# adaLN with the weights as the stationary operand, norms split between VectorE and GpSimd, and scan gates made per group of tiles

### Which function is being tuned?

```python
mod_x = jnp.einsum('bd,de->be', jax.nn.silu(c), w_ada[l]) + b_ada[l]
sh1, sc1, g1, sh2, sc2, g2 = jnp.split(mod_x[:, None, :], 6, axis=-1)
...
hx = x * (1 + sc1) + sh1
px = jnp.einsum('bld,dn->bln', hx, w_in[l])
ya = gmlp_mix(...)   # v: _normalize per head of 128, times ln_g, then a 128x128 mix over tokens, times gelu(u)
hb, o_pre, _ = mlstm_branch(...)  # conv + silu on q, k; log_i, log_f = log_sigmoid; scan in both directions
y = head_norm(concat([ya, hb]), norm_g)     # _normalize per head of 128
y = concat([y[..., :512], y[..., 512:] * sigmoid(o_pre)])
x = layer_norm(ALPHA * x + g1 * (y @ w_out), ...)
x = layer_norm(ALPHA * x + g2 * conv_ffn(x * (1 + sc2) + sh2), ...)
# in the scan, over a stretch of tokens with gates li, lf:
#   C <- exp(sum lf) * C + sum_s exp(li_s + sum of lf after s) * k_s v_s^T
```

### What does the change do?

Four things. adaLN: silu(c) is now the moving operand (2 columns) and blocks of w_ada the stationary one, so the columns come out with channels on partitions, without a copied row and transposes; the four blocks have four buffers and head the DMA queue, ahead of the constants and of the context; the later groups' input buffers shift by one. Gates: each group of a latent segment makes its own gate weights during the group before it, and the weights run to the end of the group instead of the segment, so the state is decayed once per group. Norm of v: VectorE subtracts the mean and multiplies by the gain right after the moments, GpSimd multiplies by rstd. Head norm of h: VectorE subtracts the mean and multiplies by the output gate, GpSimd multiplies by rstd.

```diff
+BLOCKS = [(sl, g, 1) for sl, g in GROUPS[:NG]]
+NB = len(BLOCKS)
...
+B_LAST = [max(n for n in range(NG) if BLOCK_OF[n] == b) for b in range(NB)]
+B_NT = [sum(GT[n] for n in range(NG) if BLOCK_OF[n] == b) for b in range(NB)]
...
     def sp_prog(sp):
+        sp.dma_start(out=cT[:], in_=cT_d).then_inc(s_cT, 16)
+        sp.dma_start(out=b_adaT[:], in_=b_ada_d).then_inc(s_cT, 16)
+        for blk in range(4):
+            sp.dma_start(out=wa[blk], in_=w_ada_d[:, blk * 512:(blk + 1) * 512].rearrange("(k p) n -> p k n", p=128)).then_inc(s_wa[blk], 16)
         sp.dma_start(out=cst[:], in_=cst_d).then_inc(s_cst, 16)
...
-            if n >= 2:
+            if n >= 3:
                 sp.wait_ge(s_mdl, n - 1)
-            sp.dma_start(out=xg[n % 2][:, :, 0:W], ...).then_inc(s_xg[n % 2], 16)
...
+            sp.dma_start(out=xg[(n - 1) % 2][:, :, 0:W], ...).then_inc(s_xg[(n - 1) % 2], 16)
+
+        for n in range(2):
+            sp.dma_start(out=xg[0][:, :, n * CTX:(n + 1) * CTX], in_=xs_d[n].rearrange("(k p) n -> p k n", p=128)).then_inc(s_xc, 16)
...
     def pe_prog(pe):
...
-            for k in range(8):
-                mm = pe.matmul(PB[b][0:2, :], lhsT=siluc[:, k, :], rhs=wa[b][:, k, :], start=(k == 0), stop=(k == 7))
-            mm.then_inc(s_adaps, 1)
-            pe.wait_ge(s_modrow, blk + 1)
+            pe.wait_ge(s_wa[blk], 16)
             if blk >= 2:
                 pe.wait_ge(s_mod, blk - 1)
             for j in range(4):
-                mm = pe.transpose(PB[2 + b][:, j * 2:j * 2 + 2], modrow[0:2, j * 128:(j + 1) * 128], ident[0:2, 0:2])
+                for k in range(8):
+                    mm = pe.matmul(PB[2 + b][:, j * 2:j * 2 + 2], lhsT=wa[blk][:, k, j * 128:(j + 1) * 128], rhs=siluc[:, k, :], start=(k == 0), stop=(k == 7))
             mm.then_inc(s_adat, 1)
...
-        def slot_gates(sl):
+        def slot_gates(b):
+            sl, g0, _ = BLOCKS[b]
+            if b:
+                pe.wait_ge(s_gw, b)
+            if g0 == 0:
+                for h in range(4):
...
-            pe.wait_ge(s_mdl, max(n for n in range(NG) if GROUPS[n][0] == sl) + 1)
-            for i in range(nt):
+            pe.wait_ge(s_mdl, B_LAST[b] + 1)
+            for i in range(B_NT[b]):
+                c0 = (4 * g0 + i) * 128
                 for k in range(8):
-                    mm = pe.matmul(PB[7][:, 32 + i * 8:40 + i * 8], lhsT=hTs[sl % 2][:, k, i * 128:(i + 1) * 128], rhs=wgb[:, sl, k, :], start=(k == 0), stop=(k == 7))
+                    mm = pe.matmul(PB[7][:, 32 + i * 8:40 + i * 8], lhsT=hTs[sl % 2][:, k, c0:c0 + 128], rhs=wgb[:, sl, k, :], start=(k == 0), stop=(k == 7))
             mm.then_inc(s_eps, 1)
...
-                if h == 1 and n in G_LAST and sl < 4:
-                    slot_gates(sl + 1)
+                if h == 1 and n in B_LAST and n < NG - 1:
+                    slot_gates(BLOCK_OF[n] + 1)
...
-            if n in G_LAST and sl < 4:
-                slot_sums(sl + 1)
+            if n in B_LAST and n < NG - 1:
+                slot_sums(BLOCK_OF[n] + 1)
...
     def act_prog(act):
...
-        def slot_weights(sl):
+        def slot_weights(b):
+            nt = B_NT[b]
+            act.wait_ge(s_gg, b + 1)
+            if b >= 2:
+                n = B_LAST[b - 2]
                 act.wait_ge(s_kw, GT0[n] + GT[n])
                 act.wait_ge(s_stt, 2 * n + 2)
-            act.activation(out=g_w[sl % 2][:, 0:nt, :], in_=g_li[:, 0:nt, :], func=AF.Exp)
-            act.activation(out=g_dec[sl % 2], in_=PB[7][:, 224:228], func=AF.Exp, scale=-1.0).then_inc(s_gw, 1)
+            act.activation(out=g_w[b % 2][:, 0:nt, :], in_=g_li[:, 0:nt, :], func=AF.Exp)
+            act.activation(out=g_dec[b % 2], in_=PB[7][:, 224:228], func=AF.Exp, scale=-1.0).then_inc(s_gw, 1)
...
     def dve_prog(dve):
...
-                        ins = dve.scalar_tensor_tensor(out=S[:, h, :], in0=S[:, h, :], scalar=g_dec[sl % 2][:, h:h + 1] if g == 0 else 1.0, in1=P, op0=ALU.mult, op1=ALU.add)
+                        ins = dve.scalar_tensor_tensor(out=S[:, h, :], in0=S[:, h, :], scalar=g_dec[BLOCK_OF[n] % 2][:, h:h + 1] if g == BLOCKS[BLOCK_OF[n]][1] else 1.0, in1=P, op0=ALU.mult, op1=ALU.add)
...
-        def v_norm(i):
+        def v_center(i):
...
-            dve.wait_ge(s_rsg, i + 1)
+            dve.wait_ge(s_mvg, i + 1)
             for g in range(4):
-                ins = dve.tensor_scalar(out=z[:, g * 128:(g + 1) * 128], in0=z[:, g * 128:(g + 1) * 128],
-                                        scalar1=mv[:, r + g, 0:1], scalar2=rstd[:, r + g:r + g + 1], op0=ALU.subtract, op1=ALU.mult)
+                ins = dve.scalar_tensor_tensor(out=z[:, g * 128:(g + 1) * 128], in0=z[:, g * 128:(g + 1) * 128],
+                                               scalar=mv[:, r + g, 0:1], in1=lng[:, g * 128:(g + 1) * 128], op0=ALU.subtract, op1=ALU.mult)
...
-        def h_norm(c):
-            dve.wait_ge(s_hrs, c + 1)
+        def h_center(c):
+            dve.wait_ge(s_hmv, c + 1)
+            dve.wait_ge(s_ogin[c % 2], 16 * (c // 2 + 1))
             for h in range(4):
-                t, n = Hq[c % 2][:, h * 128:(h + 1) * 128], 4 * (c % 2) + h
-                ins = dve.tensor_scalar(out=t, in0=t, scalar1=mv[:, n, 0:1], scalar2=rstd[:, n:n + 1], op0=ALU.subtract, op1=ALU.mult)
+                t = Hq[c % 2][:, h * 128:(h + 1) * 128]
+                ins = dve.scalar_tensor_tensor(out=t, in0=t, scalar=mv[:, 4 * (c % 2) + h, 0:1], in1=og_in[c % 2][:, h * 128:(h + 1) * 128], op0=ALU.subtract, op1=ALU.mult)
...
     def pool_prog(pool):
...
-        def v_gain(i):
+        def v_scale(i):
             pool.wait_ge(s_gvn, i + 1)
...
-            pool.tensor_tensor(out=vn[i % 2], in0=gv[i % 2], in1=lng[:], op=ALU.mult).then_inc(s_vn, 1)
+            pool.wait_ge(s_rsg, i + 1)
+            pool.tensor_tensor(out=vn[i % 2].rearrange("p (a b) -> p a b", a=4), in0=gv[i % 2].rearrange("p (a b) -> p a b", a=4),
+                               in1=rstd[:, 4 * (i % 2):4 * (i % 2) + 4].unsqueeze(2).to_broadcast([128, 4, 128]), op=ALU.mult).then_inc(s_vn, 1)
...
-        def gate_h(c):
+        def scale_h(c):
             pool.wait_ge(s_hn, c + 1)
-            pool.wait_ge(s_ogin[c % 2], 16 * (c // 2 + 1))
+            pool.wait_ge(s_hrs, c + 1)
...
-            pool.tensor_tensor(out=yq[c % 2][:, 512:1024], in0=Hq[c % 2], in1=og_in[c % 2], op=ALU.mult).then_inc(s_y, 1)
+            pool.tensor_tensor(out=yq[c % 2][:, 512:1024].rearrange("p (a b) -> p a b", a=4), in0=Hq[c % 2].rearrange("p (a b) -> p a b", a=4),
+                               in1=rstd[:, 4 * (c % 2):4 * (c % 2) + 4].unsqueeze(2).to_broadcast([128, 4, 128]), op=ALU.mult).then_inc(s_y, 1)
```

More of the change, by code:

```diff
@@ L37 @@
 GP0 = [sum(GT[:n]) // 2 for n in range(NG + 1)]
+BLOCKS = [(sl, g, 1) for sl, g in GROUPS[:NG]]
+NB = len(BLOCKS)
+BLOCK_OF = [next(b for b, (s_, g0, ng) in enumerate(BLOCKS) if s_ == sl and g0 <= g < g0 + ng) for sl, g in GROUPS[:NG]]
+B_LAST = [max(n for n in range(NG) if BLOCK_OF[n] == b) for b in range(NB)]
+B_NT = [sum(GT[n] for n in range(NG) if BLOCK_OF[n] == b) for b in range(NB)]
 G_LAST = [n for n in range(NG) if GROUPS[n + 1][0] != GROUPS[n][0]]
@@ L140, in build_nc @@
     qkT = ARENA[:, A_HT:A_HT + 8 * TOK].rearrange("p (k n) -> p k n", k=8)
-    wa = [ARENA32[:, A_HT // 2 + i * 4096:A_HT // 2 + (i + 1) * 4096].rearrange("p (k n) -> p k n", k=8) for i in range(2)]
+    wa = [ARENA32[:, o // 2 + i * 4096:o // 2 + (i + 1) * 4096].rearrange("p (k n) -> p k n", k=8) for o in (A_HT, A_KTOK) for i in range(2)]
     acc0 = sb("acc0", [128, 512])
-    modrow = acc0[0:2, :]
     xt = [sb("xt%d" % i, [128, D]) for i in range(2)]
@@ L243, in build_nc @@
     s_wg = sem("wg_landed")
-    s_wa = [sem("wa0_landed"), sem("wa1_landed")]
+    s_wa = [sem("wa%d_landed" % i) for i in range(4)]
+    s_cT = sem("c_landed")
+    s_xc = sem("ctx_landed")
     s_cstb = sem("cstb_cast")
@@ L283, in build_nc @@
     s_rsg = sem("gv_rstd")
-    s_gvn = sem("gv_normed")
+    s_gvn = sem("gv_centred")
     s_vn = sem("vn_written")
@@ L326, in build_nc @@
     s_hrs = sem("headnorm_rstd")
-    s_hn = sem("h_normed")
-    s_y = sem("h_gated")
+    s_hn = sem("h_centred_and_gated")
+    s_y = sem("h_scaled")
     s_ytr = sem("y_transposed")
@@ L366, in sp_prog @@
     def sp_prog(sp):
+        sp.dma_start(out=cT[:], in_=cT_d).then_inc(s_cT, 16)
+        sp.dma_start(out=b_adaT[:], in_=b_ada_d).then_inc(s_cT, 16)
+        for blk in range(4):
+            sp.dma_start(out=wa[blk], in_=w_ada_d[:, blk * 512:(blk + 1) * 512].rearrange("(k p) n -> p k n", p=128)).then_inc(s_wa[blk], 16)
         sp.dma_start(out=cst[:], in_=cst_d).then_inc(s_cst, 16)
-        for dst, src in ((flags, flags_d), (b_adaT, b_ada_d), (cT, cT_d), (bsT, bsT_d), (qkw, qkw_d), (qkb, qkb_d),
+        for dst, src in ((flags, flags_d), (bsT, bsT_d), (qkw, qkw_d), (qkb, qkb_d),
                          (fcw, fcw_d), (fcb, fcb_d), (cwk, cw_d), (xe, xe_d), (ef, ef_d), (gbo, gbo_d.partition_broadcast(128)),
```

(102 more changed lines are left out.)

27 lines of the change are left out of this document (8 added, 19 removed).

### Where does the old version spend its time?

The page is one execution under the profiler, slowest core; times in us unless marked ns, Lnnn a source line. Parts: engine busy times, 40 slices in busy tenths (PEclk is TensorE's granted clock), DMA queues, the critical chain, the costliest instruction groups (busy, mean ns, idle before and its releaser), DMA issues.

```text
span 1331.3 us, 20842 instructions; the slowest of 8 cores (1322.4 to 1331.3 us)
## 1 busy us (share of the span) xinstructions
PE 1076.6 (81%) x6464; PEld 545.7 (41%) x6464; DVE 861.5 (65%) x1924; ACT 578.5 (43%) x1091; POOL 624.1 (47%) x585
## 2 busy tenths in 40 slices
PE   0664899999978887973347777689999999999995
PEld 0133555564633443433234444334444444444442
DVE  0021574747568778696968888647777777756664
ACT  0022454444434443444635665656556555520000
POOL 3038433324037667481304564645455554434554
PEclk9976898999999998995558777879999999999998
DMA  9846972403005052342223564216455464233332
GB/s 173 237 127 212 215 212 88 167 14 115 2 32 165 30 154 74 101 134 89 80 76 109 138 163 131 83 55 71 49 58 62 49 72 49 32 116 121 105 127 80
DMA packets 110318, 138.63 MB, mean 104 GB/s; under 512 B 55296, under 2 KB 62720, under 8 KB 110208
## 3 DMA queue, kind: packets, MB, share of 16 engines
q1 hardware_dynamic: 54704, 114.22, 26.9%
q0 software_dynamic: 55504, 23.06, 15.1%
HBM read 137.24 MB, written 23.07 MB: 120 GB/s over the span
## 4 chain that ended last, share of the span: by engine, by line
PE 57%; DVE 19%; issue 8%; ACT 6%; DMA 4%; POOL 3%; SPq 1%; DVEq 1%; POOLq 0%; ACTq 0%
PE pball L817 22%; PE pball L835 11%; PE pball L564 6%; PE pball L573 5%; PE pball L626 3%; PE pball L504 2%; DMA s_arena<-w_ada 2%; DVE s_arena L1429 2%; PE pball L775 2%; ACT s_arena L1043 2%; POOL s_arena L1534 2%; DVE s_arena L1295 2%; DVE s_arena L1293 2%; DVE s_arena L1437 1%; DVE s_arena L1353 1%
## 5 line engine op out<-in xcount | busy, mean ns | idle before, releaser
L817 PE MATMUL pball<-s_arena 128*128 128x512 bf16 x1344 | 293.2, 382 | 2.0 <-ACT s_arena L1043 2.0
L817 PEld LDWEIGHTS pball<-s_arena 128*128 128x128 bf16 x1344 | 132.2, 98 | 162.9 <-issue 6.2
L1534 POOL TENSOR_SCALAR s_arena<-s_arena,s_mod 128x512 bf16<-128x512 f32 (+1 forms) x144 | 108.1, 766 | 188.3 <-PE pball L573 73.6
L835 PE MATMUL pball<-s_arena 128*128 128x512 bf16 x672 | 145.4, 379 | 1.6 <-DMA s_arena<-w_down 1.6
L626 PE MATMUL pball<-s_arena 128*128 128x512 bf16 x512 | 120.6, 389 | 4.9 <-ACT s_xt L932 3.0
L1079 ACT ACTIVATE s_xt<-pball,s_fcb,s_fcw 128x512 f32<-128x512 f32 x112 | 87.1, 778 | 82.9 <-PE pball L817 82.9
L1480 DVE SCALAR_TENSOR_TENSOR s_xt<-pball,s_fcw,s_xt 128x504 f32<-128x504 f32 x112 | 82.7, 738 | 58.5 <-ACT s_xt L1079 58.5
L775 PE MATMUL pball<-s_arena 128*128 128x512 bf16 x256 | 83.5, 486 | 42.6 <-DVE s_arena L1437 41.6
L1631 POOL TENSOR_TENSOR s_arena<-s_xt 128x512 bf16<-128x512 f32 x56 | 71.3, 1274 | 99.0 <-ACT s_xt L1070 98.9
L1172 DVE SCALAR_TENSOR_TENSOR s_arena<-pball,s_cwk,s_arena 128x511 f32<-128x511 f32 (+1 forms) x56 | 39.9, 712 | 106.5 <-ACT s_arena L894 105.9
L564 PE MATMUL pball<-s_arena 128*128 128x512 bf16 (+1 forms) x448 | 107.4, 388 | 0.0
(11 more groups left out here) (204 smaller groups left out, 2043.1 us busy)
## 6 DMA issues: line engine op xcount, KB each, us to landing
s_arena<-xoT SPq DMA_DIRECT2D x12, 2048.0 KB, 10.8
s_arena<-w_ada SPq DMA_DIRECT2D x64, 256.0 KB, 3.8
s_arena<-w_up POOLq DMA_DIRECT2D x42, 256.0 KB, 5.0
s_arena<-w_ada SPq DMA_DIRECT2D x4, 2048.0 KB, 18.5
s_arena<-xT SPq DMA_DIRECT2D x4, 2048.0 KB, 10.1
s_xt<-x SPq DMA_DIRECT2D x16, 512.0 KB, 4.7
x1s<-s_arena SPq DMA_DIRECT2D x16, 512.0 KB, 2.6
s_arena<-x1s SPq DMA_DIRECT2D x16, 512.0 KB, 4.2
```

The lines of the kernel that those rows point to most:

```text
L817: mm = pe.matmul(PB[2 * (u % 4) + w], lhsT=w_up[fc % NWU][:, w, k, :], rhs=h2T[:, k, g * 512:(g + 1) * 512], start=(k == 0), stop=(k == 7))
L835: mm = pe.matmul(PB[b + hlf], lhsT=gT[fc][:, i * 128:(i + 1) * 128], rhs=w_dn[fc][:, hlf * 512:(hlf + 1) * 512], start=(fc == 0), stop=(fc ...
L1534: ins = pool.tensor_scalar(out=hTs[sl % 2][:, k, g * W:(g + 1) * W], in0=xg[n % 2][:, k, 0:W], scalar1=mod[:, 8 + k, vec:vec + 1], scalar2 ...
```

### How long did it take before?

| | us |
|---|---|
| median of 3 runs (range) | 1332.24 (1330.89 to 1332.66) |
| profiled execution, its own time | 1332.8 |
| its span (slowest core; others from 1322.4) | 1331.3 |
| PE / DVE / ACT / POOL busy | 1076.6 / 861.5 / 578.5 / 624.1 |

### What was predicted before the run?

Bounds: TensorE's waits for columns and gates at the start, then back-to-back K and V matmuls, then VectorE's period in the output loop. Sum: 1332 - 30 + 18 - 4 - 26 = 1290 us, range 1262 to 1316 us.

### Did it help?

The kernel now needs 1.4% more time.

The changed kernel took 1348.92 us (median of 4 runs, 1347.70 to 1352.11) against 1332.45 us before: a ratio of 1.0139, 95% interval 1.0106 to 1.0172. It is slower by 1.4%: little, but clear of the scatter of the runs. The profiled execution's span is 1350.6 us on the slowest core. A program on all 8 cores has some executions in which the cores of one die run at a lower clock and take longer; times here are medians without those.

What follows compares the result with a forecast made beforehand.

Steps and rivals of the forecast that it cites:

- Start: Before the first latent segment: columns about 10 us earlier, one group instead of four ahead of gates another 20: -30 us.
- Segments: Latent segments: nine more gate chains, whose ScalarE table loads delay K bank evictions, 2 us TensorE stall each: +18 us.
- Output loop: Mixer's output loop: four centring operations cost 1.13 us instead of 3.29, no rstd wait; 1.7 us for 15 tiles: -26 us.
- Norm of v: Norm of v: the same centring step as in the output loop gives perhaps -4 us.
- The strongest way to a slower kernel: Each added chain holds TensorE some 8 us, +72 us; loop gains only 20 us, start 30: 1354 us; slower 0.07.

### Why was the prediction wrong?

The main cause of the slower kernel is the nine added gate chains: they made the three latent segments 38.6 us longer (221.8 to 260.4), and with the gates put back per segment, all else changed, the kernel took 1322.15 us, 0.57% less than the kernel before, measured beside it. A finer gate also lets the first segment start 21.1 us sooner after the columns, so the net price of the gates is about 17.5 us of the stage times. The other parts together are a gain.

The prediction gave 1290 us from four terms, and none came out as forecast: three fell short and one did better.

- *Start, forecast -30 us, measured -11.6 us.* Half of it was right: waiting for one group of the first segment instead of four takes away 21.1 us. The failed step is that the columns would come 10 us earlier because w_ada heads the queue. TensorE did start 18 us earlier on core 3 (23.3 us instead of 41.6), but the columns came 9.5 us later. With w_ada stationary TensorE took 54.9 us instead of 29.4 us for the same sums, and the third of the four blocks of w_ada stood 4.8 to 13.9 us, by core, behind VectorE, which waited for constants that the 8 MB had pushed back. With VectorE's wait for the constants alone moved, the columns came at 78.1 us and the kernel took 1338.17 us. The prediction priced the order of the transfers and neither the new matmuls nor what had been moved down the queue. Why the matmuls took 54.9 us is argued, not shown: each took 214 ns there, and float32 matmuls with weights of the same size took 110 ns inside a segment, so TensorE's half rate in that stage would explain all of it.
- *Segments, forecast +18 us, measured +38.6 us.* That table loads on ScalarE reach TensorE was right; the way and the size were not. The prediction had ScalarE's evictions hold the K banks and counted 2 us of stall for each of nine chains. In the trace no K matmul waited for a bank: TensorE's sum matmul waited for the gate totals, which VectorE makes behind taps that wait for ScalarE (7.5 of the 7.7 us idle in the second segment, core 3). A steady group grew by 5.2 us: 1.5 us of wait, 1.7 us because the K and V matmuls behind that wait ran at granted clock 0.50, and 2.0 us of gate and sum matmuls; the prediction had no term for the last two. Part of that work had also been there before, gathered in one chain per segment: the second segment of the kernel before was 12.5 us longer than four of its steady groups (core 3). With exp and ln replaced by copies, so that no table is loaded, the three segments fell by 21.3 us and the kernel took 1325.74 us; TensorE then had 17.1 us of half clock there instead of 42.5, which is some 12.7 us of the saving (an estimate: half of the 25.4 us). With the totals made earlier on VectorE the first wait went and another of 1.44 us came, also behind ScalarE; that kernel took 1336.91 us.
- *Output loop, forecast -26 us, measured +1.9 us.* The failed step is the price of the centring operations, taken from scalar_tensor_tensor of the same size at 1.13 us for four. That one reads PSUM; the new one reads two tensors in SBUF, and it was held for the rest of the GpSimd operation running beside it: four took 4.0 us. So had the old form been, 3.29 us with the same pair of GpSimd operations beside it, and the wait for rstd that was taken away only let VectorE run into them earlier. With these GpSimd operations cut to 8 columns the four took 1.13 us, and the loop 176.7 us instead of 202.7. The Trainium skill, "SBUF — State Buffer", Who interferes with whom, states that a VectorE instruction with two SBUF inputs contends with a GpSimd instruction that reads SBUF and that the one that starts first keeps the port; the trace agrees (0.34 us for one alone, up to 2.47 us beside GpSimd).
- *Norm of v, forecast -4 us, measured -14.4 us.* Mis-sized the other way. VectorE's operation got hardly shorter (378 to 353 ns). The gain is that it no longer waits behind the next tile's moments: the next gelu on ScalarE waited 26.7 us for GpSimd's result before, 2.6 us after. With the norm of v alone put back the kernel took 1363.43 us.

The strongest way to a slower kernel that was named, every chain holding TensorE for its whole latency, had the right stage and nearly the right time (1354 us), but the time by luck: it had 72 us of chains, a start that gains 30 and a loop that gains 20; the runs showed 39, 12 and nothing.

What stays open: why TensorE ran the adaLN matmuls at half rate, and what the new form costs without that; and how much of the output loop is the head norm's, since no run put the old one back and the loop scatters by more than 1.9 us.

### What carries over to other kernels?

A small chain that hops between engines costs the engine that sets the pace its own matmuls, a wait, and the clock behind them; before cutting one chain into four, put all three on the bill, and count the activation table loads that each pass brings. Price an operation by a row with the same operands in the same memories, with the same neighbour running, not by one of the same name and size. When large transfers are moved to the head of a queue, look at who waits for what now stands behind them.

### What did the runs show of the hardware?

- In a steady group, a TensorE wait of 1.52 us amid small matmuls was followed by 3.4 us at granted clock 0.50 (1.2 of 2.4 GHz), and it came back with every group, 20.5 us apart; in the segment between 220 and 308 us half clock made up 10.2 us. With the wait at 0.69 us the same stretch of the run without table loads showed none. A wait is not needed: in the kernel before, 3.4 us at 0.50 followed 3.7 us of float32 matmuls with few columns and no wait (293.4 us).
- VectorE operations of 0.34 us that met a GpSimd tensor_tensor of 2.48 us in SBUF ended 0.15 us after it, one at a time; one that started between two GpSimd operations took 0.34 us (768.11 us, core 3).
- 128x128 float32 weights with 2 moving columns took 214 ns per matmul instruction in the adaLN stage (27.43 us for 128), where the profile gives the granted clock as 1.00 without a record of it; the float32 sum matmuls, with weights of the same size, took 210 ns at 100 us and 110 ns in the segments of the kernel before (30 from 289.51 to 292.83 us).
- The output loop took, with the same instructions, from 192 to 204 us per core, with 59 us of half clock in the shortest and 87 to 94 in those above 202; the median of the cores is 193.8 us in one run and 202.7 us in another, so a few us of the difference between the runs above need be no effect of their edits.
